# Sums by whole squares, later turns, the first norm on Pool, and a new order of the input product's tiles

### What does this kernel compute?

```python
h = x + 0.5 * swiglu_ffn(rms_norm(x, ffn1_norm), ffn1_w_gate_up, ffn1_w_down)
u = rms_norm(h, mix_norm)
aq, ak, av, dn_raw, dn_z, dn_b, dn_a, gate_a, gate_d = split_in(u @ w_in)
# attention branch: QK norm, rotary, banded softmax with sinks
# delta branch:
qkv, new_conv = short_conv(dn_raw, conv_buf, conv_w)          # conv(4) + SiLU
dq = l2_norm(dq) * DN_DK ** -0.5                              # per head, over 128
dk = l2_norm(dk)
beta = sigmoid(dn_b)
g = -exp(dn_A_log) * softplus(dn_a + dn_dt_bias)
o_d, S = gdn_chunked(dq, dk, dvv, g, beta, S0)                # sampled tokens: gdn_recurrent
o_d = rms_norm(o_d, dn_out_norm) * silu(dn_z)
h = h + (sigmoid(gate_a) * (o_a @ w_attn_o) + sigmoid(gate_d) * (o_d @ w_dn_o)) @ w_out
y = h + 0.5 * swiglu_ffn(rms_norm(h, ffn2_norm), ffn2_w_gate_up, ffn2_w_down)
```

### What was edited?

1. The first norm of layer 0: squares and their sum move from ScalarE and VectorE to Pool.
2. TensorE makes nine matmuls on a tile of ones before its first product.
3. Beta and alpha: the eight low-part columns are written beside the high part, so that one product with a wider weight takes the place of two.
4. Delta keys and queries: the tokens are turned on TensorE, ScalarE squares a whole 128 x 512 bank at once, and VectorE sums each head. Before, the keys were squared head by head with an accumulated sum, and the queries were squared untransposed and summed by eight TensorE products. The output's norm is changed in the same way.
5. The key tiles 1, 2, 3 have the attention's tiles 12 and 13 between them; the decay, the key turns and what follows stand one to four slots later; ScalarE does `act_u0`, `act_S1` and `act_u1` ahead of the softmax in the same slots.
6. The product with the decay is made as four of 128 columns; the layer's loads of caches go through Pool's queue instead of ScalarE's.

```diff
-ORDER = (0, 1, 2, 3, 12, 4, 13, 5, 18, 6, 19, 7, ...
+ORDER = (0, 1, 12, 2, 13, 3, 4, 5, 18, 6, 19, 7, ...
...
         def pe_ba_product(L):
...
-                mm = product(banks[7][:, 0:N], U_BA % RING, k, tile_of(xh, k), tile_of(xl, k), k == 0, k == KT - 1)
+                both = slot(whi, U_BA % RING, k, k + 1)[:, 0:BA_COLS]
+                TE.matmul(banks[7][0:BA_COLS, 0:N], both, tile_of(xh, k), start=k == 0, stop=False)
+                mm = TE.matmul(banks[7][0:BA_COLS, 0:N], both, tile_of(xl, k), start=False, stop=k == KT - 1)
...
-        def pe_stats(L, n):
-            c, h = n // 4, n % 4
-            s3 = sq4.rearrange("p (h t) -> p h t", h=4)
-            if n == 0:
-                TE.wait_ge(a_conv.sem, a_conv.at(L, "sq", "q"))
-                TE.wait_ge(v_at.sem, v_at.at(L, "kT"))
-            TE.matmul(B7[:, 440 + n:441 + n], s3[:, h, tok(c)], one_col, start=True, stop=True)
-            if n == 7:
-                pe_stats_sample(L, "q")
...
+        def act_squares(L, grp, c):
+            SE.wait_ge(pe_dn.sem, pe_dn.at(L, grp + " tok", c))
+            bank = CB[c][0] if grp == "k" else CB[1][c]
+            SE.activation(squares(grp, c), bank[:, :], ACT.Square).then_inc(a_dn.sem, a_dn.mark("squares", grp, c))
+
+        def dve_squares(L, grp, c):
+            t = {"k": kss, "q": qss}[grp]
+            VE.wait_ge(a_dn.sem, a_dn.at(L, "squares", grp, c))
+            VE.tensor_reduce(t[:, 4 * c:4 * c + 4], hd4(squares(grp, c)), AX.X, ALU.add).then_inc(v_dn.sem, v_dn.mark("sum", grp, c))
+
+        def pe_q_turn(L, c):
+            if c:
+                TE.wait_ge(v_dn.sem, v_dn.at(L, "A", 1, 3))
+            else:
+                TE.wait_ge(a_dn.sem, a_dn.at(L, "K", 1))
+            pe_turn(L, c, lambda h: cvt("q", h)[:, tok(c)], CB[1][c], "q tok", (v_conv, ("silu", 1)))
...
-            TE.matmul(CB[c][1][:, :], con[:, K_GT:K_GT + P], M[c]["B"][:, :], start=True,
-                      stop=True).then_inc(pe_dn.sem, pe_dn.mark("D", c))
+            for h in range(H):
+                mm = TE.matmul(hs(CB[c][1], h), con[:, K_GT:K_GT + P], hs(M[c]["B"], h), start=True, stop=True)
+            mm.then_inc(pe_dn.sem, pe_dn.mark("D", c))
...
         def act_onorm(L, c):
-            for h in range(H):
-                SE.activation(hs(M[0][("T", "Y")[c]], h), hs(M[c]["B"], h), ACT.Square,
-                              accum_out=oss[:, 4 * c + h:4 * c + h + 1]).then_inc(a_dn.sem, a_dn.mark("oss", c, h))
+            SE.activation(M[0]["T"] if c == 0 else hd4(M[0]["Y"][:, :]), hd4(M[c]["B"][:, :]),
+                          ACT.Square).then_inc(a_dn.sem, a_dn.mark("osq", c))
...
         def pe_slot(L, s):
-            if s == 13:
+            if s == 14:
                 pe_decay(L, 0)
+            if s == 17:
                 pe_k_turn(L, 0)
                 pe_k_turn(L, 1)
-            if s == 16:
                 pe_stats_sample(L, "k")
-            if s == 19:
+            if s == 30:
+                pe_stats_sample(L, "q")
+            if s == 33:
+                pe_q_turn(L, 0)
+                pe_q_turn(L, 1)
+            if s == 20:
                 pe_decays(L)
                 pe_kk(L, 0)
...
(VectorE's slots)
-            if s == 11:
+            if s == 14:
                 dve_silu(L, 0)
-            if s == 14:
+            if s == 15:
                 dve_decay(L, 0)
...
(ScalarE's slots: moved ahead of act_exp and act_pv)
+            if s == 57:
+                act_u0(L)
+            if s == 58:
+                act_S1(L)
+            if s == 60:
+                act_u1(L)
+                act_onorm(L, 0)
...
         @block.gpsimd
...
+            for m in range(KT):
...
+                nc.gpsimd.tensor_tensor(tile_of(sq, m % 2), tile_of(x, m), tile_of(x, m), ALU.mult).then_inc(sq_done.sem, 1)
+                pool.wait_ge(sq_done.sem, m + 1)
...
+                nc.gpsimd.tensor_tensor(acc[:, :], acc[:, :], tile_of(sq, m % 2), ALU.add).then_inc(acc_done.sem, 1)
...
+                pool_loads(L)
...
         @block.tensor
...
+            pe.wait_ge(warm_in, 1)
+            for n in range(WARM):
+                nc.tensor.matmul(banks[5][:, 0:N], rs[:, 0:P], rs[:, :], start=True, stop=True)
```

More of the change, by code:

```diff
@@ L28 @@
 W_IN_TILES = 38
-ORDER = (0, 1, 2, 3, 12, 4, 13, 5, 18, 6, 19, 7, 14, 8, 15, 9, 16, 10, 17, 11, 20, 21) + tuple(range(22, 38))
+ORDER = (0, 1, 12, 2, 13, 3, 4, 5, 18, 6, 19, 7, 14, 8, 15, 9, 16, 10, 17, 11, 20, 21) + tuple(range(22, 38))
 U_G1 = 0
@@ L277, in build @@
         first_tail = ctx.enter_context(nc.semaphore("first_tail"))
+        warm_in = ctx.enter_context(nc.semaphore("warm_in"))
+        WARM = 9
         ready0 = ctx.enter_context(nc.semaphore("ready0"))
@@ L300, in build, with ba_cols @@
         y_out = ctx.enter_context(nc.semaphore("y_out"))
+        BA_COLS = 72
+        def ba_cols(t, r, lo, hi):
+            return slot(t, r, 0, KT).rearrange("p (k m) -> p k m", k=KT)[:, :, lo:hi]
         def split_head(L, u, r, use):
@@ L306, in split_head @@
             nc.scalar.wait_ge(w_used.sem, w_used.at(L, u - 2))
+            if isinstance(u, int) and u % UNITS == U_BA:
+                nc.scalar.copy(ba_cols(whi, r, 0, BA_COLS), ba_cols(raw, r, 0, BA_COLS)).then_inc(w_head.sem, 1)
+                return
             n = used_tiles(u) if isinstance(u, int) else UT
@@ L316, in split_whole @@
         def split_whole(L, u, r):
+            if isinstance(u, int) and u % UNITS == U_BA:
+                nc.vector.wait_ge(w_head.sem, w_head.at(L, u + 1))
+                nc.vector.tensor_tensor(ba_cols(whi, r, 8, 16), ba_cols(raw, r, 0, 8), ba_cols(whi, r, 0, 8).bitcast(F32),
+                                        ALU.subtract).then_inc(w_tail.sem, 1)
+                return
             n = used_tiles(u) if isinstance(u, int) else UT
@@ L634, in build @@
         kdb, hbs, rq2, btk, kss = place("kdb", 8), place("hbs", 8), place("rq2", 8), place("btk", 8), place("kss", 8)
+        qss = place("qss", 8)
         dx, abc = place("dx", 64), place("abc", 64)
@@ L790, in dve_ba @@
                            BA_[:, 0:2 * FULL].rearrange("p (b c) -> p b c", b=2)[:, :, 0:8]).then_inc(v_ba.sem, v_ba.mark("bt"))
-            VE.tensor_copy(bt[0:FULL, 16:24], BA_[0:FULL, 2 * FULL:2 * FULL + 8]).then_inc(v_ba.sem, v_ba.mark("bt2"))
+            VE.tensor_copy(bt[0:FULL, 16:24], BA_[0:FULL, 2 * FULL:2 * FULL + 8]).then_inc(v_ba.sem, v_ba.mark("bt sample"))
+            VE.wait_ge(v_ba.sem, v_ba.at(L, "bt sample"))
+            b3 = bt[:, 0:16].rearrange("p (b c) -> p b c", b=2)
+            VE.tensor_tensor(b3, b3, BA_[:, 0:2 * FULL].rearrange("p (b c) -> p b c", b=2)[:, :, 8:16],
+                             ALU.add).then_inc(v_ba.sem, v_ba.mark("bt both"))
+            VE.tensor_tensor(bt[0:FULL, 16:24], bt[0:FULL, 16:24], BA_[0:FULL, 2 * FULL + 8:2 * FULL + 16],
+                             ALU.add).then_inc(v_ba.sem, v_ba.mark("bt2"))
             VE.wait_ge(v_ba.sem, v_ba.at(L, "bt2"))
@@ L951, in pe_stats_sample, with squares @@
             TE.wait_ge(a_conv.sem, a_conv.at(L, "sq sample", grp))
+            if grp == "q":
+                TE.wait_ge(v_at.sem, v_at.at(L, "kT"))
             TE.matmul(B7[0:FULL, o:o + 1], osq[:, :], one_col, start=True,
                       stop=True).then_inc(pe_dn.sem, pe_dn.mark("stats", grp))
-        def act_k_stats(L):
-            for c in range(2):
-                SE.wait_ge(pe_dn.sem, pe_dn.at(L, "k tok", c))
-                for h in range(H):
-                    SE.activation(hs(M[0][("T", "U")[c]], h), hs(CB[c][0], h), ACT.Square,
-                                  accum_out=kss[:, 4 * c + h:4 * c + h + 1]).then_inc(a_dn.sem, a_dn.mark("kss", c, h))
+        def squares(grp, c):
+            return M[{"k": 0, "q": 1}[grp]]["TU"][:, 512 * c:512 * c + 512]
@@ L962, in dve_stats @@
+        def pe_q_turn(L, c):
[4 more added lines that the diff above has]
+            pe_turn(L, c, lambda h: cvt("q", h)[:, tok(c)], CB[1][c], "q tok", (v_conv, ("silu", 1)))
         def dve_stats(L, grp):
             o = {"k": 0, "q": 40}[grp]
+            VE.wait_ge(v_dn.sem, v_dn.at(L, "sum", grp, 1))
+            VE.tensor_scalar(st[:, o:o + 8], {"k": kss, "q": qss}[grp][:, :], 1.0, 4 * EPS, ALU.mult,
+                             ALU.add).then_inc(v_dn.sem, v_dn.mark("ss", grp))
@@ L964, in dve_stats, with dve_stats_sample @@
+        def dve_stats_sample(L, grp):
+            o = {"k": 0, "q": 40}[grp]
             VE.wait_ge(pe_dn.sem, pe_dn.at(L, "stats", grp))
[L965 to L968, removed]
             VE.tensor_scalar(st[0:32, o + 8:o + 9], B7[0:32, 408 + o:409 + o], 1.0, 4 * EPS, ALU.mult,
@@ L1139, in act_T_in @@
             SE.wait_ge(d_tout[c].sem, d_tout[c].at(L, 16))
+            if c:
+                SE.wait_ge(v_dn.sem, v_dn.at(L, "sum", "q", 1))
             SE.dma_start(M[c]["TU"][:, :].rearrange("p (h d) -> p h d", h=H), matrices(t_dram, c, 2)).then_inc(d_tin[c].sem, 16)
```

(106 more changed lines are left out.)

21 lines of the change are left out of this document (2 added, 19 removed).

### What did one profiled run look like?

One profiled execution on the slowest core, in us unless ns is written; L12 is line 12 of the kernel. 1 busy time (PEld: TensorE's weight loads), 2 busy tenths in 40 slices (PEclk: granted clock), 3 DMA queues, 4 the chain that ended last, 5 costly groups with the idle time before them and its releaser, 6 DMA issues.

```text
span 1263.2 us, 25531 instructions
## 1 busy us (share of the span) xinstructions
PE 1234.0 (98%) x10118; PEld 1219.9 (97%) x10118; DVE 896.8 (71%) x1587; ACT 584.6 (46%) x839; POOL 109.7 (9%) x201
## 2 busy tenths in 40 slices
PE   6999999999999999999999999999999999999999
PEld 6999999889999999999999999999899999999999
DVE  6777655868659877775567776568775798777755
ACT  5444443633446444443444444445444465444443
POOL 1000001066000000000000001001740000000000
PEclk9999999989999999999999999999999999999999
DMA  7455756444334555545545556555333345545555
GB/s 273 169 199 172 259 200 236 175 145 148 134 109 146 196 187 184 188 171 202 194 166 200 173 193 209 199 196 176 123 132 134 109 171 197 197 170 191 175 200 167
DMA packets 38883, 226.20 MB, mean 179 GB/s; under 512 B 4761, under 2 KB 10209, under 8 KB 13569
## 3 DMA queue, kind: packets, MB, share of 16 engines
q1 hardware_dynamic: 29088, 205.19, 46.6%
q10 hardware_dynamic: 8896, 16.37, 3.7%
q0 software_dynamic: 832, 3.72, 0.9%
HBM read 216.69 MB, written 10.85 MB: 180 GB/s over the span
## 4 chain that ended last, share of the span: by engine, by line
PE 81%; DVE 7%; ACT 5%; DMA 3%; POOL 3%; issue 2%; ACTq 0%; DVEq 0%; SPq 0%
PE bank L332 25%; PE bank L333 24%; PE bank L334 24%; DVE wlo L313 2%; ACT whi L308 2%; POOL dinv L1126 1%; POOL dtmp L1122 1%; DVE cv L870 1%; DMA a_dram<-m1B 1%; PE bank L1047 1%; PE bank L1153 1%; DMA dblk<-a_dram 1%; DMA a_dram<-m0B 1%; DMA x<-xT 1%; PE bank L1733 0%
## 5 line engine op out<-in xcount | busy, mean ns | idle before, releaser
L332 PE MATMUL bank<-xh,whi 128*128 128x264 f32 x2032 | 592.7, 292 | 11.8 <-DVE xl L2584 9.0
L333 PE MATMUL bank<-xl,whi 128*128 128x264 f32 x2032 | 578.0, 284 | 0.0
L334 PE MATMUL bank<-xh,wlo 128*128 128x264 f32 x2032 | 577.6, 284 | 0.0
L313 DVE TENSOR_TENSOR wlo<-raw,whi 128x2048 fp32r<-128x2048 f32 (+2 forms) x248 | 437.2, 1768 | 34.3 <-ACT whi L308 33.0
L332 PEld LDWEIGHTS bank<-xh,whi 128*128 128x128 f32 x2032 | 385.1, 190 | 14.4 <-DVE wlo L2577 8.9
L333 PEld LDWEIGHTS bank<-xl,whi 128*128 128x128 f32 x2032 | 385.2, 190 | 0.4
L334 PEld LDWEIGHTS bank<-xh,wlo 128*128 128x128 f32 x2032 | 383.2, 189 | 0.0
L308 ACT CAST whi<-raw 128x2048 fp32r<-128x2048 f32 (+1 forms) x191 | 354.9, 1859 | 26.6 <-PE bank L334 21.5
L332 PE MATMUL bank<-hh,whi 128*128 128x264 f32 x704 | 200.4, 285 | 0.0
L334 PE MATMUL bank<-hh,wlo 128*128 128x264 f32 x704 | 199.8, 284 | 0.0
L333 PE MATMUL bank<-hl,whi 128*128 128x264 f32 x704 | 199.3, 283 | 0.0
(11 more groups left out here) (388 smaller groups left out, 1355.3 us busy)
## 6 DMA issues: line engine op xcount, KB each, us to landing
raw<-stream SPq DMA_DIRECT2D x193, 1024.0 KB, 4.8
states<-states ACTq DMA_DIRECT2D x4, 1024.0 KB, 5.0
out_dns<-states ACTq DMA_DIRECT2D x8, 512.0 KB, 3.0
raw<-stream SPq DMA_DIRECT2D x2, 512.0 KB, 6.6
t_dram<-pair POOLq DMA_DIRECT2D x2, 512.0 KB, 6.0
kc<-kct ACTq DMA_DIRECT2D x2, 512.0 KB, 6.2
vc<-vct ACTq DMA_DIRECT2D x2, 512.0 KB, 8.2
m0TU<-t_dram ACTq DMA_DIRECT2D x2, 512.0 KB, 3.7
```

What stands on the lines that cost most here:

```text
L313: return nc.vector.tensor_tensor(slot(wlo, r, lo, hi), slot(raw, r, lo, hi), slot(whi, r, lo, hi).bitcast(F32), ALU.subtract)
L332: nc.tensor.matmul(out, wh, mh, start=start, stop=False)
L333: nc.tensor.matmul(out, wh, ml, start=False, stop=False)
L334: return nc.tensor.matmul(out, wl, mh, start=False, stop=stop)
```

### How long did it take before?

| | before |
|---|---|
| median of three runs | 1262.43 us (1262.34 to 1262.81) |
| profiled execution, its own time | 1265.03 us |
| its span | 1263.2 us |
| TensorE busy | 1234.0 us (98%) |
| VectorE busy | 896.8 us (71%) |
| ScalarE busy | 584.6 us (46%) |
| Pool busy | 109.7 us (9%) |
| granted TensorE clock, mean | 0.995 |
| first product starts | 8.98 us, after a wait of 9.0 us |
| input `x` transferred | from 1.19 us, for 6.39 us |
| low part of the first unit's second half (`wlo`, line 313) | from 11.99 us, for 1.23 us |
| the eight additions of the first norm (VectorE, line 2598) | from 19.65 us, for 3.90 us |
| Pool's operations in the triangular solve (line 1126), in the chain | up to 1.39 us, one at 1.26 us |
| softmax exponentials (ScalarE, line 1637) for one slot, in the chain | 0.99 us |

### What was expected?

TensorE, busy 98% of the span, was taken as the bound. Gains of 10.4 us, less 0.3 for the turns and 2 for new delta-chain waits, gave about 8 us: 1254.5 us, range 1250 to 1259.5.

### Did it help?

The kernel now needs 1.1% more time.

The changed kernel takes 1276.93 us (median of four runs, 1269.64 to 1279.65) against 1262.38 us before; the ratio is 1.0109 with a 95% interval of 1.0083 to 1.0136. It is slower by about 14.5 us, where about 8 us less were forecast.

A forecast was written before the change was run, and what follows sets the result against it.

The forecast's parts named there:

- The smaller beta and alpha product: Small beta/alpha product on TensorE: 24 to 16 products per layer, 16 fewer in two layers, 1.9 us gained.
- Four waits: TensorE's waits: column sums 3.2 us gained, key turns 2.5, u0 about 1.8, first norm 1.0.
- New waits in the delta chain: TensorE's delta chain: new waits put at 2 us, taken off the gains.
- The sum: Whole kernel: gains of 10.4 us, less 0.3 for turns and 2 for new waits, about 8 us.
- The start: First norm of layer 0: of its 1.5 us wait, 1.0 goes if Pool finishes sixteen operations by about 22 us.
- The warm-up: Before TensorE's first product: brings nothing, as that product's second half still waits for low-part weights at 13.2 us.
- The turns of the delta queries: Delta queries on TensorE: eight column sums become eight transposes, 0.3 us lost.
- the decay product in four parts: The split D product on TensorE: put at no change.
- The strongest way to slower: First norm: Pool at 1.3 us per operation, TensorE waits 6.4 us, mixing waits move; 1267.7 us; chance of slower 0.06.

### Why was the prediction wrong?

The main cause of the slowdown: the solved diagonal blocks of the first chunk reach TensorE too late, so that it waits 3.7 and 2.7 us for them in the two layers, and its clock stands at half for a stretch behind each wait. Measured between the same products, these two places cost 10.0 and 5.0 us, where the whole loss in the trace is 13.0 us. With Pool's solve cut from fifteen steps to five and TensorE's work unchanged, the wait vanished, TensorE's other waits stayed, and the kernel took 1260.88 instead of 1276.93 us. Even so it was not clearly faster than the kernel before (1262.29 us beside that run, the ratio 0.9972 to 1.0010), so the late blocks explain the loss, but not the whole miss of the forecast.

Point by point:

- The smaller beta and alpha product was to give 1.9 us. Right: the lag behind the kernel before falls by 0.9 us in each layer as that part passes (2.4 to 1.5 us in layer 0, 13.1 to 12.2 us in layer 1).
- Four waits were to lose 8.5 us: those before the old column sums (3.2 us), before the key turns, that is the transposes of the delta keys (3.0), before the products that use the delta rule's `u0` (2.4) and before the first norm's sums (1.5). On those waits right: 0.5 us of the 10.1 is left in the list, at the key turns.
- New waits in the delta chain were put at 2 us. **This step failed.** They are 6.4 us for the solved blocks, 4.3 us for the rotated attention keys, and 4.0 instead of 1.1 us for the delta keys that VectorE takes out of TensorE's banks: 13.6 us more. The prediction treated an earlier TensorE as a gain. But the solved blocks come from a chain on VectorE, Pool and transfers that no one had made shorter, with 0.5 us to spare where TensorE needed them (landed 291.31, needed 291.81 us). TensorE took 28.2 instead of 33.9 us from its turn of the attention's keys to that place. The chain from that turn on got longer: Pool's gather of the blocks came 0.9 us later, the solve took 17.1 instead of 15.5 us, and the load 7.6 instead of 3.7 us, as it now went out 0.4 us behind a weight load (in all seven such cases of the eight traces it took 6.5 us or more, in the nine others 5.0 us or less). A slack of 8 us in the chain, which the kernel before spent waiting for the load's slot, hid all this in the list of waits.
- The sum took TensorE's clock as given. That was wrong too. Let the lost time of a run be its span less its span times its mean granted clock. The runs of the changed kernel lose 18.2 us on average, those before 3.6 us, while the time at full clock is 1255.8 against 1257.3 us: the waits that went and those that came nearly cancel, and the rise stands in the clock. (The lost time is the most that the clock can have cost, since a wait does not grow when the clock halves.) In the trace the clock is half for 13.7 us from 296.1 us on, directly behind the 3.7 us wait. The Trainium skill, "TensorE: Matmul & The Clock Gate", section "HAM oscillation — how this bites in real kernels", says that waits for a transfer send the clock down, so that the work behind them starts at half speed. This trace agrees there, with the half clock right behind the wait.
- The start was to give 1.0 us, if Pool finished the first norm's squares and sums by about 22 us. Pool finished at 25.1 us, and the start lost 2.4 us by the end of the first block; alone, put into the kernel before, it made 1266.59 us of 1262.60. The sums did leave VectorE, but Pool's sixteen operations doubled the time of the eight VectorE operations on which TensorE's first products wait, from 3.32 to 6.54 us. The Trainium skill, "SBUF — State Buffer", section "Who interferes with whom", says that a VectorE instruction with two SBUF inputs and a GpSimd instruction that reads SBUF hold each other up; here both have these operands, and 0.42 us became 0.82 us each.
- The warm-up was to bring nothing. Right in its effect: TensorE's first products ran at full clock and waited 2.2 us in five pieces for these operands, and the clock was half again from 16.2 us on.
- The turns of the delta queries were to cost 0.3 us, and the decay product in four parts nothing. No run measures either by itself.
- The strongest way to slower, Pool at 1.3 us per operation with a 6.4 us wait for the first norm's sums, is not what happened: Pool took 0.8 us for most of them, and no such wait is in the list.

What stays open: the gather stands on Pool behind the norm of the attention's keys, which waits for VectorE. That wait ended at 256.2 us before, 261.6 in the changed kernel, 259.4 with the tiles' old order, 260.7 with the old slots as well and 258.7 with the new start alone. Which further edits make VectorE late there was not tried. Open too is why the changed kernel's clock fell at 384.8 us, for 13.7 us and with no wait over 0.25 us in the 20 us ahead of it; that stretch costs 4.0 us. With the old tile order the trace has such stretches at 331.1 and 1006.9 us; with the shortened solve it has none after 266 us until the end, in one trace. That these are an aftermath of the late blocks is suggested by that trace, not shown.

### What carries over to other kernels?

Before taking waits away from the engine that bounds a kernel, follow each input that it will need next back through the other engines and transfers, and note how long it lies ready. A chain that is on time with half a microsecond to spare is the next wait, and it does not stand in the list of waits until then. Count from a place on the bounding engine, not from the start of the span: an input that is 5.9 us later by the clock may be only 0.9 us later for the engine that needs it. Price a new wait by more than its length: read the granted clock behind the waits that the kernel already has.

### What did the runs show of the hardware that was not expected?

- A wait can cost more than itself. In layer 0 a wait of 3.7 us cost 10.0 us between the same products, with 13.7 us at half clock behind it; in layer 1 a wait of 2.7 us cost 5.0 us, with 3.4 us at half clock. It is not a fixed price: in the kernel before a wait of 1.5 us at 236.6 us had no fall behind it, one of 1.6 us at 267.4 us had 6.8 us at half clock. With the tiles' old order a wait of 2.7 us for the blocks in layer 1 had 13.7 us at half clock behind it. Runs of the same changed kernel had mean clocks of 0.983 to 0.989 and spans from 1277.8 down to 1267.8 us.
- What a load cost went with which of two was issued first. Over the eight traces, two layers each, the load of the solved blocks, 512 KB, took 6.5 to 7.6 us in the seven cases in which a 1 MB weight load had gone out 0.1 to 0.4 us ahead of it, and 3.7 to 5.0 us in the nine in which the weight load came 1.0 to 1.2 us after it. In the kernel before such a weight load, behind, took 7.2 us; in the changed kernel, ahead, 6.6 us. The second chunk's gather, 32 KB, took 6.7 us beside both, before 2.2 us.
- A 1 MB weight load issued at 216.4 us, among the cache stores that Pool's queue had sent off from 214.5 us on, took 14.7 us where the median is 4.8 us; the delta keys, which VectorE takes out of the bank behind it, then made TensorE wait 2.9 us in layer 0, against 1.1 us in layer 1, where no such stores lie in that place.
